# Attention heads scored and applied in pairs, with some reordering on VectorE and ScalarE, in a two-layer encoder trunk

**Profile.** How to read it: one execution, slowest core, us unless ns; L and a number is a source line. 1 busy time by engine, 2 the same in 40 slices (tenths; PEclk the granted TensorE clock), 3 DMA queues, 4 the chain that set the end, 5 groups by cost and what they waited for, 6 DMA issues and landing times.

```text
span 1557.0 us, 20945 instructions
## 1 busy us (share of the span) xinstructions
PE 1498.6 (96%) x7875; PEld 1259.2 (81%) x7875; DVE 1179.4 (76%) x1042; ACT 953.6 (61%) x874; POOL 14.2 (1%) x47
## 2 busy tenths in 40 slices
PE   8999999999897699999999999999999999999995
PEld 6887899998785588878878888887887887888884
DVE  6564644547565579898888888889888889888885
ACT  5444534436334377677767767776777767776774
POOL 2000000000000000000000000000000000000000
PEclk9999999999998799999999999999999999999997
DMA  9532365564420679999999999999999998998891
GB/s 299 182 122 96 131 206 162 189 204 152 145 82 28 257 268 373 357 328 374 372 312 372 371 324 364 363 344 333 390 333 333 377 368 317 373 370 286 303 359 73
DMA packets 203866, 427.88 MB, mean 275 GB/s; under 512 B 6832, under 2 KB 53936, under 8 KB 203808
## 3 DMA queue, kind: packets, MB, share of 16 engines
q1 hardware_dynamic: 202592, 423.65, 76.5%
q0 software_dynamic: 1216, 3.44, 0.9%
HBM read 426.02 MB, written 1.05 MB: 274 GB/s over the span
## 4 chain that ended last, share of the span: by engine, by line
PE 93%; DVE 4%; ACT 2%; issue 1%; DMA 0%; DVEq 0%; ACTq 0%; POOLq 0%
PE bank L1583 28%; PE bank L1585 27%; PE bank L1584 27%; PE bank L2006 2%; PE bank L2081 2%; PE bank L2007 1%; DVE wlo L936 1%; ACT whi L587 1%; PE bank L1699 1%; PE bank L1756 1%; PE bank L1598 1%; PE bank L1729 1%; PE bank L1846 0%; DVE X L1479 0%; PE bank L1700 0%
## 5 line engine op out<-in xcount | busy, mean ns | idle before, releaser
L936 DVE TENSOR_TENSOR wlo<-raw,whi 128x2048 fp32r<-128x2048 f32 x397 | 907.7, 2290 | 200.3 <-ACT whi L587 199.2
L587 ACT CAST whi<-raw 128x2048 fp32r<-128x2048 f32 x397 | 757.9, 1914 | 215.8 <-PE bank L1585 215.8
L1583 PE MATMUL bank<-whi,op_hi 128*128 128x512 f32 (+1 forms) x1176 | 445.3, 379 | 4.8 <-DVE op_lo L1271 1.8
L1585 PE MATMUL bank<-whi,op_lo 128*128 128x512 f32 (+1 forms) x1176 | 436.6, 371 | 0.0
L1584 PE MATMUL bank<-wlo,op_hi 128*128 128x512 f32 (+1 forms) x1176 | 436.5, 371 | 0.0
L1583 PEld LDWEIGHTS bank<-whi,op_hi 128*128 128x128 f32 x1176 | 223.5, 190 | 47.2 <-issue 4.0
L1585 PEld LDWEIGHTS bank<-whi,op_lo 128*128 128x128 f32 x1176 | 223.0, 190 | 38.7
L1584 PEld LDWEIGHTS bank<-wlo,op_hi 128*128 128x128 f32 x1176 | 223.5, 190 | 35.8
L1583 PE MATMUL bank<-whi,h2T_hi 128*128 128x512 f32 x544 | 215.2, 396 | 3.7 <-DVE attn L1026 2.7
L1585 PE MATMUL bank<-whi,h2T_lo 128*128 128x512 f32 x544 | 212.7, 391 | 0.0
L1584 PE MATMUL bank<-wlo,h2T_hi 128*128 128x512 f32 x544 | 212.7, 391 | 0.0
(11 more groups left out here) (281 smaller groups left out, 968.6 us busy)
## 6 DMA issues: line engine op xcount, KB each, us to landing
raw<-in_w_gate_up_moe_dram SPq DMA_DIRECT2D x223, 1024.0 KB, 7.0
raw<-in_w_down_moe_dram SPq DMA_DIRECT2D x109, 1024.0 KB, 6.9
raw<-in_w_gate_up_dense_dram SPq DMA_DIRECT2D x22, 1024.0 KB, 5.2
raw<-in_w_down_dense_dram SPq DMA_DIRECT2D x11, 1024.0 KB, 5.0
raw<-in_w_in_a_dram SPq DMA_DIRECT2D x10, 1024.0 KB, 13.5
raw<-in_w_out_dram SPq DMA_DIRECT2D x8, 1024.0 KB, 5.0
raw<-in_w_kv_shared_dram SPq DMA_DIRECT2D x6, 1024.0 KB, 5.2
raw<-in_w_mem_kv_dram SPq DMA_DIRECT2D x4, 1024.0 KB, 6.3
```

Source lines behind the costliest of these rows:

```text
L587: a.copy(whi[:, c % SPLIT, :], src).then_inc(hi_ready, 1)
L936: d.tensor_tensor(wlo[:, c % SPLIT, :], src, whi[:, c % SPLIT, :].bitcast(F32), ALU.subtract).then_inc(lo_ready, 1)
L1583: m.matmul(dst, sh, mh, start=start and i == 0, stop=False)
L1585: last = m.matmul(dst, sl, mh, start=False, stop=stop and i == n - 1)
```

**Starting point.**

| what | value |
|---|---|
| three runs | 1555.33, 1557.16, 1557.88 us (median 1557.16) |
| the profiled execution's own time / its span | 1558.88 us / 1557.0 us |
| mean granted TensorE clock | 0.980 |
| busy: TensorE, VectorE, ScalarE | 1498.6, 1179.4, 953.6 us |
| TensorE busy and clock, 70 to 110 us (layer 0's heads) | 40.00 of 40 us, clock 1.00 |
| TensorE busy and clock, 460 to 480 us (layer 1's heads) | 16.04 of 20 us, clock 0.83 |
| TensorE busy and clock, 480 to 500 us (layer 1's heads) | 15.68 of 20 us, clock 1.00 |
| TensorE busy and clock, 500 to 520 us (layer 1's heads) | 16.33 of 20 us, clock 0.83 |
| TensorE busy, DMA share, 600 to 1540 us (experts) | 933.96 of 940 us, 0.95 |
| chain that ended last, TensorE's share of the span | 93% |

**Computes.**

```
for l in 0, 1:
    h = rmsnorm(x);  q, k, v = h @ w            # layer 1: own queries, shared k and v
    layer 0, per head:  s = q k^T * scale + cum_q - cum_k, causal mask;  y = softmax(s) v
    layer 1, per head:  a = softmax(q1 k1^T) - lam * softmax(q2 k2^T), chunk mask;  y = rmsnorm(a v)
    per memory head:    y = softmax(qm mk^T) mv
    x = x + concat(y) @ w_out[l]
    x = x + (swiglu(x) if l == 0 else sum over the top 2 of 8 experts of gate * swiglu_e(x))
out = rmsnorm(x)
```

**Patch.** In layer 0, `score0` and `values0` become `score0_pair` and `values0_pair`, issued in every second turn. They interleave the products of two neighbouring heads, which lie on the two halves of the array's rows (scores) or columns (values). In layer 1 the scores of all sets and the values products of the memory heads do the same; `TURNS1` now asks for both sets of a pair in one turn. Maxima and exponentials follow in pairs in layer 0.

In layer 1 VectorE does the scalings and takes ahead of splits of weight units at several places, and the last two splits move behind head work. In the experts `back` is issued in two parts, with the 12 products of `up("U", 0, 1)` between them.

```diff
-TURNS1 = [(None, (22, 1), [2], None), (None, (23, 0), [3], None), (2, (23, 1), [4], None), (None, (24, 0), [5], None),
+TURNS1 = [(None, (22, 1), [], None), (None, (23, 0), [2, 3], None), (2, (23, 1), [], None), (None, (24, 0), [4, 5], None),
...
# VectorE, layer 0
-                if s + 2 < N0:
-                    max0(s + 2)
                 if s + 1 < N0:
                     normalise0(s + 1)
                 if s and s % 2 == 0:
                     pair_lo0(s // 2 - 1)
+                if s % 2 == 0 and s + 2 < N0:
+                    max0(s + 2)
+                    max0(s + 3)
...
# VectorE, layer 1
-            split_lo(U_KV + 6)
             for i, (qk, (p, c), sets, _) in enumerate(TURNS1):
+                if qk is not None and i >= 6:
+                    heads_T(qk)
                 normalise1(i)
+                if i == 0:
+                    split_lo(U_KV + 6)
...
-                if i == 7:
-                    head_norm(0)
                 if c == 1:
                     if p < P_OUT1:
                         take(p)
                     if PROJ[p][0] in ("kd", "qd"):
                         rotate(p, 2 * PROJ[p][1] + 1 + (PROJ[p][0] == "qd"))
+                if i == 7:
+                    head_norm(0)
+                if c == 1 and i < 9:
                     split_lo(unit_of(p) + 3)
...
             head_pair_lo(2)
-            split_lo(U_MOE + 1)
+            split_lo(U_MOE)
             sum_norm(6, 4, [acc_ready] * 3 + [unit_used], [7, 8, 9, U_MOE], x_out)
             norm_fill_lo(6)
+            split_lo(U_MOE + 1)
...
# TensorE, layer 0: scores of a pair (layer 1's are alike, without the product of pick and ncum)
+                for t in range(NT):
+                    sl = slice(P * t, P * (t + 1))
+                    w, o0 = P * (t + 1), P * t
+                    for i in range(2):
+                        rows_i = slice(HD * i, HD * (i + 1))
+                        if kind == "mem":
+                            mm = m.matmul(bank[i][:, MEM * t:MEM * (t + 1)], qmT[rows_i, c, sl], mkT[0][rows_i, c, :],
+                                          start=True, stop=True)
...
+                        else:
+                            m.matmul(bank[i][:, o0:o0 + w], qT[rows_i, c, sl], kT[rows_i, c, 0:w], start=True,
+                                     stop=False)
...
+                    for i in range(2):
+                        m.matmul(bank[i][:, o0:o0 + w], pick[:, h + i:h + i + 1].to_broadcast([P, P]), ncum[:, 0:w],
+                                 start=False, stop=False)
+                        mm = m.matmul(bank[i][:, o0 + w - P:o0 + w], ident_bf[:], causal[:], start=False, stop=True)
...
# TensorE, layer 0: values of a pair
+                for k in range(2):
+                    for i in range(2):
+                        rows_i = slice(HD * i, HD * (i + 1))
+                        cols = slice(HD * (h + i), HD * (h + i + 1))
+                        q0 = P if kind == "fox" and k == 1 else 0
+                        mm = m.matmul(b[rows_i, q0:SEQ], val[:, k, cols], probT[i][:, SEQ * k:SEQ * k + SEQ - q0],
+                                      start=k == 0, stop=k == 1)
...
# TensorE, layer 0: the turns
-                if s:
-                    values0(s - 1)
-                if s + 2 < N0:
-                    score0(s + 2)
+                if s and s % 2 == 0:
+                    values0_pair(s - 2)
+                if s % 2 == 0 and s + 2 < N0:
+                    score0_pair(s + 2)
...
# TensorE, experts
                         up("U", j, 0)
                         if j == 0 and not first:
-                            back(e)
+                            back(e, (0, 1))
                         up("U", j, 1)
+                        if j == 0 and not first:
+                            back(e, (2, 3))
```

More of the change, by code:

```diff
@@ L696, in _ @@
                     pair_hi0(s // 2 - 1)
-                if s + 2 < N0:
+                if s % 2 == 0 and s + 2 < N0:
                     exp0(s + 2)
+                    exp0(s + 3)
                 if s == 10:
@@ L819, in _ @@
                     exp1(g)
-                if c == 1:
+                if c == 1 and i < 9:
                     split_hi(unit_of(p) + 3)
@@ L827, in _ @@
             head_sqrt(2)
+            split_hi(U_MOE)
             head_pair_hi(2)
@@ L1378, in _ @@
                     head_norm(1)
-                if qk is not None:
+                if qk is not None and i < 6:
                     heads_T(qk)
@@ L1676, in small_transposes, with score0_pair @@
                 return last
-            def score0(s):
+            def score0_pair(s):
                 kind, h = HEADS0[s]
                 if s >= 2:
-                    pe.wait_ge(exp_done, s - 1)
+                    pe.wait_ge(exp_done, s)
                 if s == 0:
@@ L1689, in score0 @@
                     pe.wait_ge(proj_out, takes(P_A + 3 * (h // 4) + 1))
-                b = bank[s % 2]
-                po, c = HD * (h % 2), h // 2
+                c = h // 2
                 for t in range(NT):
                     sl = slice(P * t, P * (t + 1))
+                    w, o0 = P * (t + 1), P * t
[4 more added lines that the diff above has]
+                                          start=True, stop=True)
+                            if t == NT - 1:
+                                mm.then_inc(score_ready, 1)
+                        else:
+                            m.matmul(bank[i][:, o0:o0 + w], qT[rows_i, c, sl], kT[rows_i, c, 0:w], start=True,
+                                     stop=False)
                     if kind == "mem":
-                        mm = m.matmul(b[:, MEM * t:MEM * (t + 1)], qmT[po:po + HD, c, sl], mkT[0][po:po + HD, c, :],
-                                      start=True, stop=True)
                         continue
[L1698 to L1703, removed]
+                    for i in range(2):
+                        m.matmul(bank[i][:, o0:o0 + w], pick[:, h + i:h + i + 1].to_broadcast([P, P]), ncum[:, 0:w],
+                                 start=False, stop=False)
+                        mm = m.matmul(bank[i][:, o0 + w - P:o0 + w], ident_bf[:], causal[:], start=False, stop=True)
+                        if t == NT - 1:
+                            mm.then_inc(score_ready, 1)
             def transposes0(s):
@@ L1714, in transposes0, with values0_pair, score1_pair @@
                 tr.then_inc(pT_ready, 1)
-            def values0(s):
+            def values0_pair(s):
                 kind, h = HEADS0[s]
                 pr = s // 2
-                pe.wait_ge(pT_out, s + 1)
+                pe.wait_ge(pT_out, s + 2)
                 if kind == "fox" and h % 4 == 0:
                     pe.wait_ge(proj_out, takes(P_A + 3 * (h // 4) + 2))
-                if s % 2 == 0 and pr:
+                if pr:
                     pe.wait_ge(fill_lo, int(FILL[1]) + pr)
-                pT, b = probT[s % 2], bank[3]
-                po = HD * (h % 2)
-                cols = slice(HD * h, HD * (h + 1))
+                b = bank[3]
                 val = v if kind == "fox" else mv[0]
[L1729 to L1732, removed]
-                else:
[L1734 to L1743, removed]
+                for k in range(2):
[5 more added lines that the diff above has]
+                                      start=k == 0, stop=k == 1)
+                        if k == 1:
+                            mm.then_inc(pv_ready, 1)
+            def score1_pair(g):
+                kind, h = SETS1[g]
+                if g:
+                    pe.wait_ge(exp_done, S1 + g)
+                else:
                     pe.wait_ge(proj_out, takes(21))
@@ L1746, in score1 @@
                     pe.wait_ge(qk_out, h // 2 + 2)
-                b = bank[g % 2]
-                po, c = HD * (h % 2), h // 2
+                c = h // 2
                 for t in range(NT):
                     sl = slice(P * t, P * (t + 1))
+                    w, o0 = P * (t + 1), P * t
+                    for i in range(2):
+                        rows_i = slice(HD * i, HD * (i + 1))
+                        if kind == "mem":
+                            mm = m.matmul(bank[i][:, MEM * t:MEM * (t + 1)], qmT[rows_i, c, sl], mkT[1][rows_i, c, :],
+                                          start=True, stop=True)
+                            if t == NT - 1:
+                                mm.then_inc(score_ready, 1)
+                        else:
+                            m.matmul(bank[i][:, o0:o0 + w], qT[rows_i, c, sl], kT[rows_i, c, 0:w], start=True,
+                                     stop=False)
                     if kind == "mem":
-                        mm = m.matmul(b[:, MEM * t:MEM * (t + 1)], qmT[po:po + HD, c, sl], mkT[1][po:po + HD, c, :],
-                                      start=True, stop=True)
                         continue
[L1755 to L1758, removed]
+                    for i in range(2):
```

(51 more changed lines are left out.)

**Effect.** Change in run time: -2.2%.

The changed kernel took 1520.95 us (median; 1519.55 to 1521.91 in four runs) against 1556.24 us before. The ratio is 0.9775, with a 95% interval of 0.9756 to 0.9794: 35.3 us faster, where 20 us had been forecast.

The account below looks back on a forecast made before the run. TensorE was taken to bound the kernel nearly everywhere. Terms of 12.7, 4, 2 and 3.8 us summed to 22.5 us, less 2.5 us for longer turns, giving 1537 us with a range of 1527 to 1549 us.

Parts of the forecast that it names:

- 6 us were counted there for pairs and reordering: Layer 1's heads: 4 us, half of 7.9 us of TensorE work removed by pairs, plus 2 us for the reordering.
- Layer 0: both halves overlap, about 12.7 us: Layer 0's heads: fox pairs save 4.8 us scores, 4.8 us values; memory heads 1.1 us and two values pairs, 1 us each.
- Layer 1: 7.9 us of work removed, of which half counts, because TensorE idles there: Layer 1's heads: 4.8 + 1.1 + 2 us less TensorE work; 4 us counted, TensorE being idle about a fifth of the time.
- The reordering: 2 us: The new order attacks the transposes' wait for scaled probabilities, 5.2 us in all; 2 us of it counted.
- Experts: 3.8 us from the split return: Experts' return: its wait for X, 4.4 us in 8 waits, covered by 12 products in seven of eight, 3.8 us less.
- 2.5 us taken off for longer turns: Deduction of 2.5 us from the summed 22.5 us, for waits that the longer turns bring.
- Slower through a falling clock: Layer 1: pairs lengthen scores-to-transposes chain, TensorE idles, clock falls; some 28 us longer, about 1566 us; slower's chance 0.06.

**Why the prediction had the direction right and the size wrong.**

The main cause of the 35.3 us is that products of two heads on opposite halves of TensorE's array run at the same time. With the turns and the new order kept and most of this overlap removed, the kernel took 1544.49 us, 23.5 us more than the changed kernel's 1520.95. About 3.8 us of overlap were still left in that kernel, by an estimate from its rows: one pair of memory scores in each layer at 1.1 us, and two pairs of values at 0.8 us. The second cause is the new order of VectorE and ScalarE in layer 1: with it alone undone the kernel took 1529.12 us, 8.2 us more. The two are not independent, so their sum of 31.7 us is no exact account. What failed is the account of layer 1: 6 us were counted there for pairs and reordering, less 2.5 us for longer turns, and its heads alone gave 19.1 us.

- *Layer 0: both halves overlap, about 12.7 us.* The mechanism was right, for the columns too, which had only been assumed: two heads' values took 0.79 us where one took 0.80. The stage gave 15.5 us. The query-key product was mis-sized: it was put at 0.8 us by likeness to the values product. But the trace before has the two query-key parts of a head's scores from 99.31 to 99.72 and from 100.05 to 100.68, so 0.41 + 0.63 = 1.04 us. Six pairs make 1.4 us of the gap. Of the rest, about 1.4 us, some 1.0 us fits the fewer changes between half-width and full-width products: in the changed kernel three transposes followed by a dense product cost 0.25 us (97.14 to 97.39), followed by a half-width product 0.42 us (100.35 to 100.77), and each of the six pairs saves one such change. The Trainium skill, "TensorEngine Tiling (Array Packing)", Key Properties, says that a change of tiling mode drains TensorE. The 0.17 us between the two fit that, but no run here isolates a change of mode.
- *Layer 1: 7.9 us of work removed, of which half counts, because TensorE idles there.* This step failed. The work removed is 10.7 us by the timelines: six pairs of sets at 1.26 us each (2.62 to 1.36), one pair of memory scores at 1.1 us and two pairs of values at 1.0 us. And nearly all of it counts. Pairs took 9.0 us off layer 1's heads where VectorE and ScalarE kept their old order (99.30 to 90.28), and 13.1 us where they had the new one (93.31 to 80.22, with the granted clock up from 0.93 to 0.96). With these products kept apart again, the memory scores aside, 9.6 of the 10.7 us were back, and the stage was 10.2 us longer (80.22 to 90.40). TensorE's idle time there is a few waits at known products, for VectorE's answers to TensorE's own earlier products. With the old order it grew by 2.3 us as the pairs came (13.9 to 16.2), with the new one by 0.2 us (9.5 to 9.7): it swallowed little of the saved work.
- *The reordering: 2 us.* This term was mis-sized too: the reordering brought 8.2 us. The estimate looked at one wait, for scaled probabilities (5.2 us in all), of which 4.2 us are still there. The waits that went are others, for the head output, for the values that VectorE copies out of TensorE's banks, and for the transposed queries. With the pairs in place the new order shortens layer 1's heads from 90.28 to 80.22 us. Of these 10.1 us, 6.5 us are idle time (16.2 to 9.7), and 3.5 us are busy time of the same products, at a granted clock of 0.96 instead of 0.90.
- *Experts: 3.8 us from the split return.* Mis-sized: the stage gave 1.5 us. The wait for `X`, seven times some 0.6 us, is gone, and a wait of some 0.65 us for a weight unit's low part stands in its place. VectorE is busy some 86% of the experts' time, and the split that TensorE now waits for still stands behind the adds in VectorE's order. With the return in one part again, the experts' stage was 1.1 us longer (1013.26 us against 1012.21).
- *2.5 us taken off for longer turns.* In layer 0 they cost one wait of 0.55 us. In layer 1 alone, without the new order, the pairs did raise idle time (13.9 to 16.2 us), so the worry had ground, but the same change held its cure.
- *Slower through a falling clock.* It did not come. The granted clock in layer 1's heads rose from 0.92 to 0.96, while TensorE's idle time there fell from 13.9 to 9.7 us. That the shorter gaps raised it is not shown: with most of the overlap removed TensorE idled only 8.6 us there, at a clock of 0.94.

The range of 1527 to 1549 us missed mainly because two cautions, halving layer 1's work and giving 2 us to the reordering, pointed the same way. The experts' term erred the other way, by 2.3 us.

**What to carry to other kernels.**

In this kernel, products that fill half of the rows or half of the columns came in twos at the price of one, where the two stood next to each other with no full-width product between them. Interleaving them one by one was not needed: two values products issued one head after the other took 0.81 us together, where one takes 0.80. Where full-width products of the scores stood between two heads' products, nothing overlapped, and one pair's turn took 5.51 us instead of 3.29.

Idle time of the bounding engine was no reason to halve the work taken off it: 10.7 us of work removed shortened layer 1's heads by 9.0 us at worst. Look at what each wait is for. If it is for an answer to that engine's own earlier output, expect most of the saving to come through; that this is the reason here is argued from the waits and not shown by a run of its own. When a change takes away one wait of an engine that another engine feeds in order, follow that other engine's list to the next thing it owes: the wait may reappear there, as it did in the experts.

**What the runs showed of the hardware.**

The granted clock of the dense stage behind layer 0, the same code in all six kernels, is not the same in all of them. It was 1.00 in the two shortest (212.62 and 212.57 us), 0.99 in two (214.06 and 214.05 us) and 0.98 in two (215.18 and 215.27 us). In four of the kernels, those at 1.00 and at 0.98, all that stands ahead of this stage is the same too. One stretch of TensorE thus swings by 2.7 us with nothing changed in it or ahead of it. These are means of the two levels, 2.4 and 1.2 GHz. In the changed kernel TensorE had waited 2.98 us in this stage for a weight unit's low part, up to 175.86 us, and the clock was 0.75 from 170 to 180 us. The same wait of 2.98 us, up to 175.18 us, stands in the kernel with the experts' return in one part, whose clock stayed at 1.00. So the wait alone does not bring the fall, and what does is open. Two of the rows:

```profile
138.99:351.61 212.62, 208.13 (x1475) 195.73 (x1474) 109.39 (x92) 91.07 (x87) 1.08 (x2) 1.00 0.54 182
```

```profile
140.12:355.39 215.27, 210.78 (x1475) 198.40 (x1473) 109.38 (x92) 91.04 (x87) 1.08 (x2) 0.98 0.54 180
```

The first is of the changed kernel with VectorE's and ScalarE's old order in layer 1, the second of the changed kernel with layer 1's pairs undone. A difference of 2 us between two stages is therefore read beside their clock.
